# Attention's division by the row sums on GpSimd, and the weighted values' copy out of PSUM on the vector engine

## What was changed

GpSimd multiplies the four score tiles of each quad by the inverted row sums; the vector engine still inverts them. The copy of the weighted values into `mixed` moves from ScalarE to the vector engine, at the end of each step k from 3 on. ScalarE waits for that copy where it squares `mixed`.

```diff
+                for k in range(QUADS):                       # GpSimd
+                    n = QUADS * l + k
+                    b = n % SCB
+                    pool.wait_ge(s_rs, n + 1)
+                    for u in range(4):
+                        m = pool.tensor_scalar(sc[:, b, u, :], sc[:, b, u, :], rsum[:, b, u:u + 1], None, ALU.mult)
+                    m.then_inc(s_pn, 1)
...
                 for i in range(2):                           # ScalarE, hyena
+                    if i == 0:
+                        sa.wait_ge(s_pvc, QUADS * (l + 1))
                     gn(4 + i)
...
-                def weighed(k):                              # ScalarE, attention
-                    hp_, g0 = QUAD_OF[k]
-                    n = QUADS * l + k
-                    rows = 8 if g0 < 4 else 4
-                    sa.wait_ge(s_pv, n + 1)
-                    got = ps[:, 6, 256 * (n % 2):256 * (n % 2) + 256]
-                    sa.copy(quad_columns(mixed[:, 2 + hp_, :], g0), columns(got, rows)).then_inc(s_pvc, 1)
...
-                    if k >= 3:
-                        weighed(k - 3)
...
                     if k in (QUADS, QUADS + 1):
+                        sa.wait_ge(s_pvc, QUADS * l + 6 + 2 * (k - QUADS))
                         gn(2 + k - QUADS)
...
-                def normed(k):                               # vector engine, attention
+                def inverted(k):
                     n = QUADS * l + k
                     b = n % SCB
                     ve.wait_ge(s_pr, n + 1)
-                    step(ve.reciprocal(rsum[:, b, :], ssum[:, b, :]))
-                    for u in range(4):
-                        m = TS(sc[:, b, u, :], sc[:, b, u, :], rsum[:, b, u:u + 1], None, M)
-                    m.then_inc(s_pn, 1)
+                    ve.reciprocal(rsum[:, b, :], ssum[:, b, :]).then_inc(s_rs, 1)
+
+                def weighed(k):
+                    hp_, g0 = QUAD_OF[k]
+                    n = QUADS * l + k
+                    rows = 8 if g0 < 4 else 4
+                    ve.wait_ge(s_pv, n + 1)
+                    got = ps[:, 6, 256 * (n % 2):256 * (n % 2) + 256]
+                    ve.tensor_copy(quad_columns(mixed[:, 2 + hp_, :], g0), columns(got, rows)).then_inc(s_pvc, 1)
...
                     if 1 <= k <= QUADS:
-                        normed(k - 1)
+                        inverted(k - 1)
                     if 2 <= k < QUADS + 2:
                         turned(k - 2)
...
                     if k in (TAIL_DONE, TAIL_DONE + 1):
                         onorm(l, 1, k - TAIL_DONE)
+                    if k >= 3:
+                        weighed(k - 3)
                     if k >= QUADS:
                         t = 2 * (k - QUADS)
                         ve.wait_ge(*hp.at(l, "tr", t))
```

## The computation

```python
def neighbourhood_attention(p, rpb):
    ...
        s = jnp.einsum('bqhd,bkwhd->bhqkw', qr, kb).astype(jnp.float32) + bias
        s = jnp.where(col_ok[:, None, :], s, -jnp.inf)
        pr = jax.nn.softmax(s.reshape(bsz, B_HEADS, GRID_W, kh * GRID_W), axis=-1)
        pr = pr.reshape(s.shape).astype(vb.dtype)
        return jnp.einsum('bhqkw,bkwhd->bqhd', pr, vb)
    ...
def encoder_layer(x, lp):
    x = x + 0.5 * swiglu(rms_norm(x, lp['norm_ffn1']), lp['ffn1_w_in'], lp['ffn1_w_out'])
    ...
    ya = rwkv7_mixer(pa, lp)
    yb = group_rms_norm(neighbourhood_attention(pb, lp['na_rpb']), lp['na_out_norm'], B_HEADS)
    yc = group_rms_norm(hyena_mixer(pc, lp), lp['hy_out_norm'], C_GROUPS)
    mixed = jnp.concatenate([ya, yb, yc], axis=-1).astype(x.dtype)
    x = x + mixed @ lp['w_out']
    x = x + 0.5 * swiglu(rms_norm(x, lp['norm_ffn2']), lp['ffn2_w_in'], lp['ffn2_w_out'])
    return x
```

## The kernel as it stood

| what | value |
|---|---|
| median of 3 runs | 3338.72 us (3335.6 to 3345.19) |
| span of the profiled execution | 3341.8 us |
| PE busy | 3229.7 us (97%) |
| DVE busy | 2441.0 us (73%) |
| ACT busy | 1296.1 us (39%) |
| POOL busy | 86.1 us (3%) |
| attention stage, layer 1: 973 to 1037 us | DVE busy 14.24 of the 15 us from 985 to 1000, PE 14.12, ACT 9.89, POOL 0 |

### Its profile

One profiled execution on the slowest core, in us unless ns is written; L12 is line 12 of the kernel. 1 busy time (PEld: TensorE's weight loads), 2 busy tenths in 40 slices (PEclk: granted clock), 3 DMA queues, 4 the chain that ended last, 5 costly groups with the idle time before them and its releaser, 6 DMA issues.

```text
span 3341.8 us, 62748 instructions
## 1 busy us (share of the span) xinstructions
PE 3229.7 (97%) x25596; PEld 3036.0 (91%) x25596; DVE 2441.0 (73%) x4488; ACT 1296.1 (39%) x2435; POOL 86.1 (3%) x116
## 2 busy tenths in 40 slices
PE   8999999999988999999999999999999889999998
PEld 7999999888776999999989999998877669999997
DVE  6877777654879577677887877776458876776766
ACT  5333334222445443333543343342134634333333
POOL 0001100000000000000001000000000000000000
PEclk9999999999999999999999999999999989999999
DMA  3222223221042222222222312232300521122221
GB/s 111 70 84 77 88 70 120 74 100 66 4 153 108 76 64 70 66 75 65 75 70 81 94 57 84 82 117 70 120 24 22 199 80 50 61 71 76 67 76 70
DMA packets 89262, 266.27 MB, mean 80 GB/s; under 512 B 10152, under 2 KB 18472, under 8 KB 87696
## 3 DMA queue, kind: packets, MB, share of 16 engines
q1 hardware_dynamic: 84656, 248.35, 22.6%
q0 software_dynamic: 4320, 13.91, 1.4%
HBM read 232.33 MB, written 29.88 MB: 78 GB/s over the span
## 4 chain that ended last, share of the span: by engine, by line
PE 87%; DVE 8%; issue 2%; ACT 1%; DMA 1%; SPq 0%; POOL 0%; DVEq 0%; ACTq 0%
PE ps L1031 51%; PE ps L1111 36%; DMA wring<-wa 1%; DVE wl L2417 1%; PE ps L1607 0%; DVE sc L3070 0%; DMA x<-xT 0%; DVE uv L3022 0%; DVE gl L2611 0%; DVE x L2320 0%; DVE M2X L2793 0%; ACT sqb L1718 0%; DVE sc L3081 0%; DVE olocal L2919 0%; DVE Mrk L2780 0%
## 5 line engine op out<-in xcount | busy, mean ns | idle before, releaser
L1111 PE MATMUL ps<-gh,wh 128*128 128x384 f32 x2488 | 839.1, 337 | 24.2 <-DVE gl L2616 13.7
L1111 PE MATMUL ps<-gh,wl 128*128 128x384 f32 x2488 | 834.5, 335 | 0.0
L1111 PE MATMUL ps<-gl,wh 128*128 128x384 f32 x2488 | 834.5, 335 | 0.0
L1111 PEld LDWEIGHTS ps<-gh,wh 128*128 128x128 f32 x2488 | 468.9, 188 | 33.1 <-issue 10.5
L1031 PE MATMUL ps<-act_high,wh 128*128 128x384 f32 x1408 | 478.4, 340 | 2.0 <-DVE act_low L2483 2.0
L1031 PE MATMUL ps<-act_high,wl 128*128 128x384 f32 x1408 | 471.9, 335 | 0.0
L1031 PE MATMUL ps<-act_low,wh 128*128 128x384 f32 x1408 | 471.8, 335 | 0.0
L1111 PEld LDWEIGHTS ps<-gl,wh 128*128 128x128 f32 x2488 | 469.2, 189 | 0.5
L1111 PEld LDWEIGHTS ps<-gh,wl 128*128 128x128 f32 x2488 | 469.1, 189 | 0.0
L2320 DVE SCALAR_TENSOR_TENSOR x<-ps,x 128x384 f32<-128x384 f32 x416 | 227.1, 554 | 225.1 <-PE ps L1031 224.6
L1739 ACT CAST wh<-wring 128x512 fp32r<-128x512 f32 (+2 forms) x260 | 183.2, 706 | 466.3 <-PE ps L1031 389.7
(11 more groups left out here) (306 smaller groups left out, 4973.0 us busy)
## 6 DMA issues: line engine op xcount, KB each, us to landing
wring<-wa SPq DMA_DIRECT2D x244, 512.0 KB, 3.5
wring<-wa SPq DMA_DIRECT2D x128, 256.0 KB, 2.6
wring<-wa SPq DMA_DIRECT2D x64, 192.0 KB, 2.3
bias<-bias SPq DMA_DIRECT2D x24, 512.0 KB, 7.6
conv_q_k<-stage SPq DMA_DIRECT2D x28, 384.0 KB, 2.5
kern_rows<-kst POOLq DMA_DIRECT2D x24, 256.0 KB, 3.4
outT<-x SPq DMA_DIRECT2D x2, 3072.0 KB, 9.7
kern<-kern_rows SPq DMA_DIRECT2D x12, 512.0 KB, 7.2
```

The lines of the kernel that those rows point to most:

```text
L1111: m = pe.matmul(out, lhs[a], rhs[b], start=start and n == 0, stop=stop and n == 2, skip_group_check=onto)
```

## Forecast, written ahead of the run

The prediction took the vector engine to set the pace in the stretch's first and last parts, TensorE in the middle. Its sum, 2 x (4.8 - 4.0) = 1.6 us lost, gave 3341 us, range 3330 to 3354.

## Measured

Slower: a run takes 0.65% more time than it did.

The changed kernel took 3362.11 us (median of 6 runs, 3360.1 to 3369.31) beside 3341.84 us of the kernel before in the same comparison: a ratio of 1.0065, 95% interval 1.0055 to 1.0075. It is slower by about 20 us, 10 us per layer, outside the predicted range.

The account below looks back on a forecast made before the run.

Parts of the forecast that it names:

- The vector engine is relieved by about 0.7 us per quad: Attention stretch, each quad: the vector engine loses four multiplications, 1.14 us, and takes a copy estimated at 0.4 us.
- GpSimd needs some 2.4 us per quad, the price of its copy of the same tile: Division on GpSimd: four multiplications priced at its plain copy's 592 ns each, some 2.4 us per quad.
- Most quads hide the longer way, and the stage gains 4 us per layer: Between division and transposes: gains of 1.7 us in first three quads, about 2 in last DVE-bound ones, 0.3 between.
- The 1.3 us more that were forecast: Added latency per quad before the transposes, which mostly start about two to four us after the division.
- The stage's end gives back 4.8 us per layer: Last weighted-values copy waits for the last attention product; Hyena's first addition starts near 1042.7 instead of 1037.88.
- If GpSimd needs 0.94 us per tile, about 3352 us: Strongest way to slower (chance of slower 0.28): 3.8 us per quad eats the gain, adding late-quad waits of 1 to 2.

## Looking back

### Why the prediction was wrong

The kernel became about 20 us slower (3362.11 beside 3341.84 us, ratio 1.0065) where no change was forecast, 3341 us. Two causes, of nearly the same size, make up most of it. The division on GpSimd takes 3.63 us per quad instead of 1.14 on the vector engine, and the transposes wait for it: that is the one the forecast missed. The other, which it foresaw, is the place of the last copy of the weighted values in the vector engine's queue. Of 9.7 us lost in layer 1 of the profile, 4.8 lie ahead of the last attention product, 3.9 between it and the first Hyena addition, and 1.0 in Hyena. Alone, the division on GpSimd cost 10.9 us and the copy on the vector engine 14.0 us over the 3339.42 us of the kernel before.

- *The vector engine is relieved by about 0.7 us per quad.* Right: four multiplications, 1.14 us together, went, and the copy that came takes 0.6 us by its row, 0.44 from its start to the start of the next instruction (990.05 to 990.49 us).
- *GpSimd needs some 2.4 us per quad, the price of its copy of the same tile.* This is the step that failed. The copy takes 592 ns, the multiplication by a column 947: 3.63 us per quad where nothing disturbed it, half as much again. The Trainium skill, GPSIMD Engine Reference, section Engine selection, calls one-input elementwise work there roughly line-rate. This trace does not bear that out: the four tiles took 3.63 us against 1.14 on the vector engine, and the measurement decides.
- *Most quads hide the longer way, and the stage gains 4 us per layer.* Wrong: it lost 4.8. In the kernel before the transposes of layer 1 started 0.74 to 3.73 us after the division's end. The 1.3 us more that were forecast fit into nine of these twelve gaps, the 2.5 us that it became into about half. The transposes waited eight times in layer 1, 7.4 us. With the division alone on GpSimd and the copy left on ScalarE the kernel took 3350.32 us, though the vector engine had 1.14 us per quad less to do. With two of four tiles on GpSimd, 1.99 us per quad, 3.7 and 4.3 of the 4.8 us came back. The gain itself was doubtful too: in the stretch from the ninth to the twelfth quad, late in the stage, ScalarE (12.95 of 13.20 us) and TensorE (12.40) had been busier than the vector engine (12.09). No run shows what the relief is worth with GpSimd's time hidden.
- *The stage's end gives back 4.8 us per layer.* Right in mechanism: the last copy, ahead of the RWKV outputs in an in-order queue, waited 4.08 us for the last attention product. (That product ended at 1034.89 us in the kernel before, and did not last until the outputs were done at 1037.4, as the prediction read it; its sum does not rest on that.) Of the forecast 4.8 us, 0.8 were a later start of that product; the other 4.0 compare with the 3.9 measured behind it. With that one copy behind the outputs the way from product to Hyena fell from 8.02 to 4.63 us. With the copy moved and the division left on the vector engine it was 8.02 us again, and the kernel 3353.4 us.
- *If GpSimd needs 0.94 us per tile, about 3352 us.* This rival named the price that came true and undersized what follows. It let the waits eat the gain and add 1 to 2 us per layer in the late quads; the loss ahead of the last product was 4.8. Of that, 2.7 us lie between the last quad's scores and the last product alone (15.3 us instead of 12.6). A late transpose delays the vector engine's copy of it, which stands ahead of the next quad's scores in that engine's order; this chain fits the waits (the vector engine waited seven times for transposes in layer 1, 6.7 us, before three times, 2.2 us), and no run isolates it.

The last 1.0 us per layer, within Hyena, goes with TensorE's granted clock, which nothing held fixed, so that as a cause it is not shown. Over the six kernels and two layers each, the first ten us of Hyena had a clock of 1.00 three times, and the way through Hyena was then 71.0 to 71.2 us; nine times the clock was 0.72 to 0.88, and the way 71.6 to 73.6 us. In all six stretches behind 6.4 us of standing still (last copy ahead of the outputs) the clock was at 0.50, the lower of its levels, 1.2 of 2.4 GHz, as Hyena began; behind 2.5 to 2.8 us of standing still (last copy elsewhere) it was there, or nearly, in three of six, layer 2 of the kernel before among them.

### What to carry to other kernels

Price an operation on another engine by a row of the same operation; where the trace has none, take the dearest of its kind and see whether the plan survives that. Work moved off a busy engine gains only if its longer time still fits between the moment its input is ready and the moment its result is needed: here four tiles, 3.63 us, did not fit, and two, 1.99 us, nearly did. And when a copy moves to another engine's queue, look at its last instance: what stands behind it there will wait for whatever it waits for, and a change of one place can be worth as much as the engine's time.

### What the runs showed of the hardware

GpSimd and the vector engine slowed each other in places. The multiplications of the changed kernel (min, median, max ns), and an addition of two SBUF tiles on the vector engine, after and then before:

```profile
L1027 POOL TENSOR_SCALAR sc<-sc,rsum x96: 914/926/1645, 979.3 to 2686.4; 128x256 f32<-128x256 f32 x96
...
L2896 DVE TENSOR_TENSOR state<-state,inject x32: 291/292/511, 883.0 to 2640.5; 128x128 f32<-128x128 f32 x32
```

```profile
L2896 DVE TENSOR_TENSOR state<-state,inject x32: 291/292/295, 883.9 to 2633.1; 128x128 f32<-128x128 f32 x32
```

Before, the addition never took more than 295 ns; beside GpSimd's multiplications it took up to 511, and a multiplication up to 1645 instead of 914. The two quads of GpSimd in whose time the vector engine made two additions of 768 columns, both inputs in SBUF, took 8.34 us, the next two 7.24. The Trainium skill, SBUF — State Buffer, section Who interferes with whom, has it that a vector instruction with two SBUF inputs contends with a GpSimd instruction that reads SBUF, and that the order of issue decides which of the two is blocked. This trace agrees: the longest multiplication of layer 1, 1.64 us, started 0.1 us behind one of those two additions, and the two additions of layer 1 that took 0.50 and 0.51 us ran while GpSimd multiplied. Not every meeting cost time: a third, at 979.94 us, took 0.29 us beside a multiplication. It is a small part of the loss: 947 ns in the mean against 914 at best.
